# Expert biases of a mixture-of-experts layer: added at the begin of the expert loop in place of a block behind it

## The chip, the cores and the metric

One core of a Trainium2 chip. Its engines are TensorE (PE), VectorE (DVE), ScalarE (ACT), GpSimd (POOL) and SyncE (SP, which issues transfers); each has an instruction queue of its own, and they meet at semaphores. The metric is the device time of one execution in microseconds; the figure for a kernel is the median of several runs.

## The reference

One layer of an encoder over 1024 tokens of 1024 features (16 more meta tokens only serve the attention): normalisation, two groups of attention heads, an output projection and a residual sum, then a mixture of 32 experts, of which each token takes 4. The change is in that last part:

```python
logits = h @ w_router + b_router
top_val, top_idx = lax.top_k(logits, 4)
gates = softmax(top_val)
# for each chosen expert e of a token, with its gate:
y += gate * (clamped_swiglu(x @ w_mlp1[e] + b_mlp1[e]) @ w_mlp2[e] + b_mlp2[e])
h = h + y
```

All arithmetic is in float32. The bias part of the sum, gate times `b_mlp2[e]` over a token's four experts, is a product of a dense 1024x32 table of gates (28 zeros in each row) with the 32x1024 table `b_mlp2`.

## The kernel before, in words

The program is a row of blocks, with a barrier of all engines between two: projections, window attention, differential attention, `route`, `experts`, `combine`. Inside a block each engine's instructions run in the order in which they are written; a `wait_ge` holds back everything behind it on its engine.

`route` (L1075) goes over 8 tiles of 128 tokens. It stores the residual rows in the table `sum_dram` and the normalised rows in `v_dram` (both in device memory), picks four experts for each token, and scatters each pick's row number and gate into `slot_dram`, ordered by expert. `gates` holds the gates, 128 x 8 tiles x 4; `chosen` holds, for each tile and pick, a row of 32 with a one at the expert (L1291). At the start it also fills the 256 spare rows of `sum_dram` from the input (L1171), a transfer from memory to memory.

`experts` (L1445) loops over jobs. A job is one expert with up to 256 of its rows. It has three bodies (`turn`, L1509): for one half of 128 rows, for one half and a few more, for two halves. SyncE loads the expert's weights in 12 pieces of 1 MB, six ahead (`load`, L1534). ScalarE rounds a piece to a high part, VectorE subtracts that to get a low part (`split`, L1646 and L1756), and TensorE makes three products of each. GpSimd gathers the rows of the next job (L1579), TensorE turns them (`transpose_x0`, L1897), and at a job's end GpSimd adds its rows, scaled by the gates, to `sum_dram` (L1624: a scatter that accumulates). Ahead of the loop stand the first gather, the transposes of its rows, and the splits of the first three pieces.

`combine` (L2023) comes behind the loop. SyncE loads the 1024 rows of `sum_dram` in nine pieces, ScalarE loads `b_mlp2` and an identity matrix, VectorE makes the dense table of gates out of `chosen` and `gates`, TensorE turns it (L2070), ScalarE copies it to SBUF, TensorE multiplies it with `b_mlp2` (L2077: 16 products of 128x512, each of which the profile shows as two records), VectorE adds each tile to the rows (L2095), and ScalarE stores them in the output (L2062).

Of the kernel before, what the change touches and what calls it, by code (L numbers as in the profile page):

```python
# [18 lines left out]
F32 = mybir.dt.float32  # L19
# [3 lines left out]
ALU = mybir.AluOpType  # L23
# [3 lines left out]
P = 128  # L27
# [1047 lines left out]
def route(nc, a, mixed, gates, jobs, chosen, sum_dram, v_dram, slot_dram, weights):  # L1075


    with ExitStack() as ctx:
# [22 lines left out]
        idf = sb("idf", [P, 8])  # L1101
# [132 lines left out]
        def _(dve):  # L1234
# [46 lines left out]
            def choose(u):  # L1281
# [7 lines left out]
                step(dve.tensor_copy(idf[:, :], idx[:, :]))  # L1289
                for k in range(TOP_K):  # L1290
                    ins = dve.tensor_scalar(chosen[:, u, k, :], cst[:, C_EXP:C_EXP + N_EXP], idf[:, k:k + 1], None, ALU.is_equal)  # L1291
                step(ins)
                dve.tensor_reduce(sel[:, :], chosen[:, u, :, :].rearrange("p k e -> p e k"), AX.X, ALU.add).then_inc(sel_done, 1)

            def place(u):
# [7 lines left out]
                for k in range(TOP_K):  # L1303
                    step(dve.tensor_tensor_reduce(junk[:, :], chosen[:, u, k, :], pos[:, :], 1.0, 0.0, ALU.mult, ALU.add,
                                                  dst[:, u, k:k + 1]))
# [139 lines left out]
def experts(nc, a, jobs, v_dram, slot_dram, sum_dram):  # L1445
# [3 lines left out]
    with ExitStack() as ctx:  # L1449
# [4 lines left out]
        RAW, SPL, AHEAD = 6, 4, 3  # L1454
# [19 lines left out]
        ident = sb("ident5", [P, P])  # L1474
        gl_ps = ps("gl_ps", [P, 2, 2, 512])
# [20 lines left out]
        passed = sem("wait_passed")  # L1496
# [12 lines left out]
        def turn(eng, op, j, *args):  # L1509
# [4 lines left out]
            with eng.Else():  # L1514
                with eng.If(both > 0):
                    op(j, "few", *args)
                with eng.Else():
                    op(j, "one", *args)

# [13 lines left out]
        def _(sp):  # L1533
# [34 lines left out]
            sp.wait_ge(b1_landed, n * 16 + 16)  # L1568
            sp.sem_inc(passed, 1)

        @block.gpsimd
        def _(pool):
# [30 lines left out]
            gather(0)  # L1603
            n = job_count(pool)
# [33 lines left out]
        def _(act):  # L1638
# [96 lines left out]

            keep_x0(0)
# [8 lines left out]
        def _(dve):  # L1745
# [137 lines left out]

            keep_x0(0)
# [7 lines left out]
        def _(pe):  # L1892
# [122 lines left out]
            pe.wait_ge(const_landed, 16)  # L2015
# [4 lines left out]

def combine(nc, a, gates, chosen, sum_dram, out):  # L2023


    with ExitStack() as ctx:  # L2026
        sb = lambda n, s, d=F32: ctx.enter_context(nc.sbuf_tensor(n, s, d))
        sem = lambda n: ctx.enter_context(nc.semaphore(n))
        h2 = sb("h2_in", [P, NT, D])
        b2 = sb("b2", [N_EXP, D])  # L2030
        ident = sb("ident6", [P, P])
        dense = sb("dense", [P, NT, N_EXP])
        gt = sb("gates_t", [N_EXP, NT * P])
        gt_ps = ctx.enter_context(nc.psum_tensor("gt_ps", [N_EXP, 2, 512], F32))
        b_ps = ctx.enter_context(nc.psum_tensor("b_ps", [P, 3, 2, 512], F32))
        pieces = [(t, 0, D) for t in range(NT - 1)] + [(NT - 1, 0, D // 2), (NT - 1, D // 2, D)]
        NQ = len(pieces)
        y_sem = [sem(f"yk_landed{i}") for i in range(NQ)]
        o_sem, dense_done = sem("out_stored"), sem("dense_done")
        small_in, gt_ready, gt_copied, b_ready = sem("small_landed"), sem("gates_turned"), sem("gates_copied"), sem("b_ready")  # L2040
        based, scaled = sem("sum_begun"), sem("choice_scaled")
        block = ctx.enter_context(nc.Block())

        def load(eng, i):
            t, n0, n1 = pieces[i]
            eng.dma_start(h2[:, t, n0:n1], sum_dram[t * P:(t + 1) * P, n0:n1]).then_inc(y_sem[i], 16)

        @block.sync
        def _(sp):
            for i in range(NQ):  # L2050
                load(sp, i)

        @block.scalar
        def _(act):
            act.dma_start(b2[:, :], a["b_mlp2"][0]).then_inc(small_in, 16)  # L2055
            act.dma_start(ident[:, :], a["consts"][:, C_ID:C_ID + P]).then_inc(small_in, 16)
            act.wait_ge(gt_ready, 1)
            act.copy(gt[:, :], gt_ps[:, :, :].rearrange("e b n -> e (b n)")).then_inc(gt_copied, 1)  # L2058
            for i, (t, n0, n1) in enumerate(pieces):
                act.wait_ge(y_sem[i], 16)  # L2060
                act.wait_ge(based, i + 1)
                act.dma_start(out[0, t * P:(t + 1) * P, n0:n1], h2[:, t, n0:n1]).then_inc(o_sem, 16)  # L2062
            act.wait_ge(o_sem, 16 * NQ)

        @block.tensor
        def _(pe):
            pe.wait_ge(small_in, 32)
            pe.wait_ge(dense_done, TOP_K)
            for t in range(NT):
                ins = pe.transpose(gt_ps[:, t // 4, (t % 4) * P:(t % 4 + 1) * P], dense[:, t, :], ident[:, :])  # L2070
            ins.then_inc(gt_ready, 1)
            pe.wait_ge(gt_copied, 1)
            for t in range(NT):
                if t >= 3:
                    pe.wait_ge(based, t - 2)
# [100 lines left out]
```

## Time and profile before

| | |
|---|---|
| median of three runs | 2551.15 us (2548.8 to 2552.63) |
| the profiled execution's own time | 2551.15 us |
| its span | 2549.5 us |
| TensorE busy | 2318.1 us, 91% of the span |
| VectorE, ScalarE, GpSimd busy | 1846.9, 1475.4, 450.9 us |
| mean granted clock of TensorE, of its full speed | 0.955 |
| experts | about 887 to 2504 us |
| `combine` | about 2508 to the end |

The span runs from the first to the last event of the profiled execution. "Busy" leaves out register, branch, semaphore and transfer-issuing instructions; those stand in the timeline with a q behind the engine's name (SPq, ACTq), as does an engine's sequencer (PEq). PEld is TensorE's loading of weights. In brackets behind a row stands the idle time of its engine just before, and what ended it. The clock of a window is the share of TensorE's full 2.4 GHz that was granted; 0.50 is 1.2 GHz.

### The profile page before, as it was taken

Reading aid. Unit: us, or ns where it says so; the run is one execution under the profiler, and the core shown is the slowest. Engines: PE = TensorE matmul, PEld = TensorE weight load, DVE = VectorE, ACT = ScalarE, POOL = GpSimd, SP = SyncE. Lnnn points to the kernel's source line nnn. Section 1 sums busy time; section 2 is a strip of 40 time slices with the busy share of each in tenths; the row PEclk is TensorE's granted clock in tenths of the full one; section 3 lists DMA queues with packets and bytes.
Section 4 is the critical chain, followed back from the end, with each engine's and each line's share of the span. In section 5 each row is a group of like instructions: output and inputs, shape, how many; then the busy total and the mean of one; then the engine's idle time right before and its main releaser. Section 6 shows DMA issues by size and latency. Waiting matters only on the chain. (4 is left out here: it accounts for less than half of the span.)

```text
span 2549.5 us, 35078 instructions
## 1 busy us (share of the span) xinstructions
PE 2318.1 (91%) x10673; PEld 1731.6 (68%) x10674; DVE 1846.9 (72%) x2397; ACT 1475.4 (58%) x1730; POOL 450.9 (18%) x517
## 2 busy tenths in 40 slices
PE   6999698999979569999899989999999998998995
PEld 5778565555548457777778767777777777777772
DVE  4576456999956468787876778777877778788872
ACT  4232355888834257676664566656666566677661
POOL 0133000111102212121111212112111121122210
PEclk9999798999989779999999999999999999999995
DMA  4243802332016299898986789987988779899985
GB/s 154 70 126 92 179 10 82 67 67 59 9 62 108 61 343 368 273 367 283 374 300 224 254 277 343 320 269 259 326 310 291 250 257 366 295 320 391 358 287 183
DMA packets 257890, 575.88 MB, mean 226 GB/s; under 512 B 24976, under 2 KB 57104, under 8 KB 253568
## 3 DMA queue, kind: packets, MB, share of 16 engines
q1 hardware_dynamic: 235232, 518.14, 58.7%
q0 software_dynamic: 21088, 52.30, 9.2%
q10 hardware_dynamic: 1488, 4.39, 0.4%
q8 instruction: 46, 0.75, 0.1%
q14 instruction: 36, 0.29, 0.0%
HBM read 532.44 MB, written 61.19 MB: 233 GB/s over the span
## 5 line engine op out<-in xcount | busy, mean ns | idle before, releaser
L1758 DVE TENSOR_TENSOR wlo<-raw,whi 128x2048 fp32r<-128x2048 f32 x387 | 879.8, 2289 | 258.1 <-ACT whi L1650 251.5
L1650 ACT CAST whi<-raw 128x2048 fp32r<-128x2048 f32 x387 | 729.8, 1910 | 186.6 <-PE gl_ps L1929 140.4
L1931 PE MATMUL gl_ps<-whi,xt_hi 128*128 128x512 f32 x1056 | 419.3, 397 | 37.5 <-PEq L1975 23.7
L1933 PE MATMUL gl_ps<-whi,xt_lo 128*128 128x512 f32 x1056 | 413.2, 391 | 0.0
L1932 PE MATMUL gl_ps<-wlo,xt_hi 128*128 128x512 f32 x1056 | 413.0, 391 | 0.0
L1931 PEld LDWEIGHTS gl_ps<-whi,xt_hi 128*128 128x128 f32 x1056 | 199.2, 189 | 89.3 <-issue 24.6
L1933 PEld LDWEIGHTS gl_ps<-whi,xt_lo 128*128 128x128 f32 x1056 | 199.2, 189 | 42.9
L1932 PEld LDWEIGHTS gl_ps<-wlo,xt_hi 128*128 128x128 f32 x1056 | 199.5, 189 | 39.9
L1931 PE MATMUL y_ps<-whi,ht_hi 128*128 128x512 f32 x512 | 212.3, 415 | 0.0
L1933 PE MATMUL y_ps<-whi,ht_lo 128*128 128x512 f32 x512 | 206.6, 403 | 0.0
L1932 PE MATMUL y_ps<-wlo,ht_hi 128*128 128x512 f32 x512 | 206.5, 403 | 0.0
L1579 POOL DMA_INDIRECT xg<-v_dram,idn x67 | 98.8, 1475 | 497.6 <-PE t_ps L1901 463.4
L720 DVE CUSTOM_DVE_ANT_0 e<-s_ps,zero,meta_nm 128x1024 f32<-128x1024 f32 x128 | 163.5, 1278 | 11.7 <-DVE dsb L735 9.6
L1624 POOL DMA_INDIRECT sum_dram<-ys,idc x64 | 102.2, 1597 | 389.8 <-ACT ys L1694 306.2
L1929 PE MATMUL gl_ps<-wlo,xt_hi 128*64 128x512 f32 x416 | 164.6, 396 | 0.0
L1928 PE MATMUL gl_ps<-whi,xt_hi 128*128 128x512 f32 x416 | 162.4, 390 | 0.0
L648 ACT ACTIVATE e<-e,nm 128x1040 f32<-128x1040 f32 x128 | 149.1, 1165 | 8.7 <-DVE nm L720 7.7
L833 PE MATMUL o_ps<-pt,v_all 128*64 128x512 f32 (+1 forms) x288 | 138.9, 605 | 0.0
L484 PE MATMUL pp<-w_in_hi,ut_hi 128*128 128x512 f32 (+3 forms) x344 | 132.4, 385 | 2.4 <-DVE ut_lo L345 2.4
L485 PE MATMUL pp<-w_in_lo,ut_hi 128*128 128x512 f32 (+3 forms) x344 | 129.3, 376 | 0.0
L486 PE MATMUL pp<-w_in_hi,ut_lo 128*128 128x512 f32 (+3 forms) x344 | 128.2, 373 | 0.0
L1933 PEld LDWEIGHTS y_ps<-whi,ht_lo 128*128 128x128 f32 x512 | 100.3, 196 | 22.6
(268 smaller groups left out, 3783.7 us busy)
## 6 DMA issues: line engine op xcount, KB each, us to landing
raw<-in_w_mlp SPq DMA_DIRECT2D x390, 1024.0 KB, 6.3
b<-in_b_mlp SPq DMA_DIRECT2D x33, 1024.0 KB
k_st<-qk_dram SPq DMA_DIRECT2D x32, 260.0 KB, 7.5
xs<-in_x SPq DMA_DIRECT2D x16, 512.0 KB, 5.5
w_in_raw<-in_w_in SPq DMA_DIRECT2D x32, 256.0 KB, 3.2
q_st<-qk_dram SPq DMA_DIRECT2D x32, 256.0 KB, 6.7
qk_dram<-qk_hi SPq DMA_DIRECT2D x24, 256.0 KB, 2.4
qk_dram<-qk_lo SPq DMA_DIRECT2D x24, 256.0 KB, 2.9
```

Of the source, the lines that this page charges most:

```text
L484: pe.matmul(out, ut_hi[:, k, cols(i)], whi[:, s, 0:w], start=(k == 0), stop=False)
L485: pe.matmul(out, ut_hi[:, k, cols(i)], wlo[:, s, 0:w], start=False, stop=False)
L648: act.activation(e[:, n % 2, i, :], e[:, n % 2, i, :], ACT.Exp, bias=nm[:, k:k + 1], scale=-1.0, accum_out=total[:, n % 16, i:i + 1]).then ...
L720: dve.tensor_tensor_reduce(e[:, n % 2, i, 0:SEQ], S(i), zero[:, :], -1.0, meta_nm[:, (n // NT) % 2, at:at + 1], ALU.add, ALU.min, nm[:, k: ...
L833: ins = pe.matmul(o_ps[DV:P, :], vt, pt[0:r, g % 2, c, :], start=(c == 0), stop=(c == 8), skip_group_check=True)
L1650: act.copy(whi[:, k % SPL, :], raw[:, k % RAW, :]).then_inc(hi_done, 1)
L1758: dve.tensor_tensor(wlo[:, k % SPL, :], raw[:, k % RAW, :], whi[:, k % SPL, :].bitcast(F32), ALU.subtract).then_inc(lo_done, 1)
L1928: ins = pe.matmul(bank, xh[:, 1, kc, :], hi, start=start, stop=stop, skip_group_check=True)
L1929: ins = pe.matmul(bank[0:FEW], xh[:, 1, kc, 0:FEW], lo, start=False, stop=stop, skip_group_check=True)
L1931: pe.matmul(bank, xh[:, half, kc, :], hi, start=start, stop=False, skip_group_check=True)
L1932: pe.matmul(bank, xh[:, half, kc, :], lo, start=False, stop=False, skip_group_check=True)
L1933: return pe.matmul(bank, xl[:, half, kc, :], hi, start=False, stop=stop, skip_group_check=True)
```

## The change

`combine` is gone. Its products now run in `experts`, ahead of the loop, and their result is added to `sum_dram` there:

- `route` keeps the number of each picked expert in a small table, `picks` (128 x 8 x 4); `chosen` is now 128 x 4 x 32, written anew for each tile.
- SyncE's first three transfers in `experts` are the identity matrix, the numbers 0 to 31, and `b_mlp2`; the six weight pieces follow.
- VectorE makes the dense table in three instructions on 1024 elements each: compare the 32 picks of a row with the 32 numbers, multiply by the gates, sum over the four picks.
- TensorE turns it, ScalarE copies it into `lin`, and TensorE makes the 16 products, tile by tile into two pairs of banks that the loop uses later. ScalarE copies each tile to one of four buffers (`stage`), and GpSimd adds it to `sum_dram` by an accumulating transfer of 0.5 MB.
- TensorE waits for all eight copies before it turns the first gathered rows. GpSimd waits for all eight additions before its loop.
- Behind the loop SyncE waits for the last scatters, copies `sum_dram` to the output in four transfers of 1 MB, and waits for these.

```diff
-def route(nc, a, mixed, gates, jobs, chosen, sum_dram, v_dram, slot_dram, weights):
+def route(nc, a, mixed, gates, picks, jobs, sum_dram, v_dram, slot_dram, weights):
...
-                step(dve.tensor_copy(idf[:, :], idx[:, :]))
+                step(dve.tensor_copy(picks[:, u, :], idx[:, 0:TOP_K]))
...
 # experts, SyncE
-            load(0, e0)
-            load(1, e0)
             sp.dma_start(ident[:, :], a["consts"][:, C_ID:C_ID + P]).then_inc(const_landed, 16)
-            for k in range(2, RAW):
+            sp.dma_start(numbers[:, :], a["consts"][:, C_EXP:C_EXP + N_EXP]).then_inc(const_landed, 16)
+            sp.dma_start(b2[:, :], a["b_mlp2"][0]).then_inc(const_landed, 16)
+            for k in range(RAW):
                 load(k, e0)
...
+            for half in range(2):
+                sp.wait_ge(y_stored[half], n * 16)
             sp.sem_inc(passed, 1)
+            for i in range(4):
+                r = slice(i * SEQ // 4, (i + 1) * SEQ // 4)
+                sp.dma_start(out[0, r, :], sum_dram[r, :]).then_inc(out_stored, 16)
+            sp.wait_ge(out_stored, 64)
...
 # experts, GpSimd, ahead of the loop
             keep(idc, idn, idx_kept)
+            for t in range(NT):
+                pool.wait_ge(b_copied, t + 1)
+                pool.dma_start(sum_dram[t * P:(t + 1) * P, :], stage[:, t % STAGE, :], accum_op=ALU.add
+                               ).then_inc(b_stored[t % STAGE], 16)
...
             gather(0)
+            for i in range(STAGE):
+                pool.wait_ge(b_stored[i], 16 * (NT // STAGE))
...
 # experts, ScalarE, ahead of the loop
+            act.wait_ge(gt_ready, 1)
+            act.copy(lin[0:N_EXP, :, :], t_ps[0:N_EXP, :, :]).then_inc(gt_copied, 1)
+            for t in range(NT):
+                act.wait_ge(b_ready, t + 1)
+                if t >= STAGE:
+                    act.wait_ge(b_stored[t % STAGE], 16 * (t // STAGE))
+                act.copy(stage[:, t % STAGE, :].rearrange("p (c n) -> p c n", n=512), bias_banks(t)).then_inc(b_copied, 1)
             keep_x0(0)
...
 # experts, VectorE, ahead of the loop
+            dve.wait_ge(const_landed, 48)
+            dve.tensor_tensor(share, numbers[:, :].unsqueeze(1).broadcast_to((P, NT * TOP_K, N_EXP)), each(picks), ALU.is_equal
+                              ).then_inc(share_done, 1)
+            dve.wait_ge(share_done, 1)
+            dve.tensor_tensor(share, share, each(gates), ALU.mult).then_inc(share_done, 1)
+            dve.wait_ge(share_done, 2)
+            dve.tensor_reduce(dense, share.rearrange("p (t k) e -> p t e k", k=TOP_K), AX.X, ALU.add).then_inc(dense_done, 1)
             keep_x0(0)
...
 # experts, TensorE, ahead of the loop
-            pe.wait_ge(const_landed, 16)
+            pe.wait_ge(const_landed, 48)
+            pe.wait_ge(dense_done, 1)
+            for t in range(NT):
+                ins = pe.transpose(t_ps[0:N_EXP, t // 4, (t % 4) * P:(t % 4 + 1) * P], sg[:, 0, t * N_EXP:(t + 1) * N_EXP], ident[:, :])
+            ins.then_inc(gt_ready, 1)
+            pe.wait_ge(gt_copied, 1)
+            for t in range(NT):
+                if t >= 2:
+                    pe.wait_ge(b_copied, t - 1)
+                for c in range(2):
+                    ins = pe.matmul(bias_banks(t)[:, c, :], lin[0:N_EXP, t // 4, (t % 4) * P:(t % 4 + 1) * P],
+                                    b2[:, 512 * c:512 * c + 512], start=True, stop=True)
+                ins.then_inc(b_ready, 1)
+            pe.wait_ge(b_copied, NT)
             transpose_x0(0)
...
-def combine(nc, a, gates, chosen, sum_dram, out):
...
```

TensorE from the begin of `experts` to the branch into the loop, before (L1901 is `transpose_x0`, L1507 reads the number of jobs, L1504 a job's kind):

```order
L1891 UNCONDITIONAL_BRANCH
L1901 MATMUL t_ps<-ident,xg 128x128 x8
L1507 TENSOR_LOAD jobs
L1507 ISA x2
L2018 UNCONDITIONAL_BRANCH
L2018 ISA
L1504 TENSOR_LOAD jobs
L1504 ISA x2
L1512 COMPARE_AND_BRANCH
```

and with the change, up to the same transposes (L2057 turns the gates, L2064 are the products, in pairs by tile):

```order
L1930 UNCONDITIONAL_BRANCH
L2057 MATMUL t_ps<-ident,sg 32x128 x8
L2064 MATMUL y_ps<-b,lin 128x512 x2
L2064 MATMUL gl_ps<-b,lin 128x512 x2
L2064 MATMUL y_ps<-b,lin 128x512 x2
L2064 MATMUL gl_ps<-b,lin 128x512 x2
L2064 MATMUL y_ps<-b,lin 128x512 x2
L2064 MATMUL gl_ps<-b,lin 128x512 x2
L2064 MATMUL y_ps<-b,lin 128x512 x2
L2064 MATMUL gl_ps<-b,lin 128x512 x2
L1940 MATMUL t_ps<-ident,xg 128x128 x8
```

Eight transposes and 16 products now stand ahead of the transposes of the first gathered rows.

SyncE behind the loop, before (L1568 waits for the last weight pieces, L2046 loads the residual rows in the next block):

```order
L1556 COMPARE_AND_BRANCH
L1567 ISA
L1568 ISA
L1449 UNCONDITIONAL_BRANCH
L2048 UNCONDITIONAL_BRANCH
L2046 DMA h_in<-sum_dram 128x1024 x7
L2046 DMA h_in<-sum_dram 128x512 x2
L2026 UNCONDITIONAL_BRANCH
```

and with the change:

```order
L1566 COMPARE_AND_BRANCH
L1577 ISA
L1578 ISA
L1584 DMA out_h<-sum_dram 16x16384 x4
L1450 UNCONDITIONAL_BRANCH
```

The copy to the output, each of its transfers as 16 runs of 64 KB, stands in the same block; the branch into the next block and that block's nine loads are gone.

## Rows read from the trace of the kernel before

**Rows 1.** The chain of waits at the end: start, duration (us), what.
```profile
2509.36 5.49 DMA ident<-in_consts
...
2514.89 1.90 PE gt_ps L2070 x8
...
2517.87 27.68 PE b_ps L2077 x32
```

**Rows 2.** Timeline of the end, all engines: start, duration, what, [idle before <-releaser].
```profile
2496.55 1.57 POOL L1624 DMA_INDIRECT sum_dram<-ys,idc  x1 [0.30 <-issue]
2503.83 0.19 POOL L1585 COPY idc<-idm 128x2 uint32<-128x2 uint32 x1 [5.70 <-DMA sum_dram<-ys,idc]
...
2508.61 4.36 SPq L2046 DMA_DIRECT2D h_in<-sum_dram  x9
...
2514.89 1.89 PE L2070 MATMUL gt_ps<-ident,dense 128*32 128x128 f32 x8 [22.46 <-DMA ident<-in_consts]
2516.82 1.00 ACT L2058 COPY gates_t<-gt_ps 32x1024 f32<-32x1024 f32 x1 [23.09 <-PE gt_ps L2070]
...
2523.07 24.29 ACTq L2062 DMA_DIRECT2D out_h<-h_in  x9
...
2545.65 1.28 DVE L2095 TENSOR_TENSOR h_in<-h_in,b_ps 128x512 f32<-128x512 f32 x2 [2.19 <-PE b_ps L2077]
```

**Rows 3.** Windows: us; busy of PE, PEld, DVE, ACT, POOL; clock; DMA share; GB/s.
```profile
901.00:916.00 15.00, 1.97 (x9) 1.60 (x9) 7.92 (x4) 9.59 (x6) 2.68 (x2) 0.50 1.03 376
916.00:2493.00 1577.00, 1486.77 (x6736) 1172.71 (x6736) 1236.53 (x981) 1011.39 (x819) 305.43 (x284) 0.98 0.89 307
2493.00:2508.50 15.50, 0.00 (x0) 0.00 (x0) 1.35 (x1) 0.73 (x2) 3.50 (x4) 0.59 0.40 68
2508.50:2549.50 41.00, 29.56 (x40) 11.48 (x40) 12.54 (x16) 1.00 (x1) 0.00 (x0) 0.50 0.54 210
```

**Rows 4.** Timeline of the experts' begin, all engines, as in rows 2.
```profile
888.87 1.00 SPq L1540 DMA_DIRECT2D raw<-in_w_mlp  x2
...
889.91 0.50 SPq L1552 DMA_DIRECT2D ident<-in_consts  x1
...
901.49 1.94 PE L1901 MATMUL t_ps<-ident,xg 128*128 128x128 f32 x8 [23.71 <-DMA xg<-v_dram,idn]
...
903.47 1.01 ACT L1675 CAST xt_hi<-t_ps 128x1024 fp32r<-128x1024 f32 x1 [33.23 <-PE t_ps L1901]
904.38 5.50 ACT L1650 CAST whi<-raw 128x2048 fp32r<-128x2048 f32 x3
904.51 1.22 DVE L1817 TENSOR_TENSOR xt_lo<-t_ps,xt_hi 128x1024 fp32r<-128x1024 f32 x1 [23.30 <-ACT xt_hi L1675]
906.31 6.70 DVE L1758 TENSOR_TENSOR wlo<-raw,whi 128x2048 fp32r<-128x2048 f32 x3 [0.57 <-ACT whi L1650]
...
915.98 0.79 PE L1931 MATMUL gl_ps<-whi,xt_hi 128*128 128x512 f32 x1 [12.55 <-PEq L1975]
```

**Rows 5.** Waits of TensorE over the whole span: total us, times, longest.
```profile
PE gl_ps L1931 <- PEq L1975: 23.7, 2, 12.5
```

**Rows 6.** Timeline at the other entry into that loop body.
```profile
1472.64 0.79 PE L1931 MATMUL gl_ps<-whi,xt_hi 128*128 128x512 f32 x1 [11.16 <-PEq L1975]
```

**Rows 7.** VectorE groups by form: busy us, mean ns of one.
```profile
L2095 DVE TENSOR_TENSOR h_in<-h_in,b_ps 128x1024 f32<-128x1024 f32 x7 | 8.5, 1221 | 23.5 <-PE b_ps L2077 23.5
...
L1250 DVE TENSOR_REDUCE hs<-hsq 128x8 f32<-128x512 f32 x8 | 5.5, 686 | 0.3
L1293 DVE TENSOR_REDUCE sel<-chosen 128x32 f32<-128x128 f32 x8 | 3.0, 380 | 0.3
```

**Rows 8.** DMA issues: KB each, median us from issue to landing.
```profile
out_h<-h_in ACTq DMA_DIRECT2D x7, 512.0 KB, 2.6
...
sum_dram<-ys,idc POOLq DMA_INDIRECT x64, 9.2
...
b<-in_b_mlp ACTq DMA_DIRECT2D x1, 128.0 KB, 4.0
```

**Rows 9.** DMA queues, 715 to 760 us: packets, MB, share of 16 engines.
```profile
q0 software_dynamic: 112, 1.31, 6.9%
...
sum_dram<-in_x POOLq DMA_DIRECT2D x1, 7.8
```

**Rows 10.** DMA queues, 2490 to 2508 us.
```profile
q0 software_dynamic: 432, 1.05, 35.3%
```

**Rows 11.** DMA in 40 slices of 2508 to 2550 us.
```profile
GB/s 0 78 285 316 388 412 414 425 425 414 414 396 224 0 0 355 144 0 246 254 0 152 347 0 47 421 31 0 367 133 0 250 250 0 152 347 0 236 263 0
```

More of the change, by code:

```diff
@@ L1441, in _, with experts @@
             pe.matmul(r_ps[0:1, 128 + 2 * NJ:128 + 3 * NJ], ec[:, 2:3], ej[:, 2, :], start=True, stop=True).then_inc(cnt_ready, 1)
-def experts(nc, a, jobs, v_dram, slot_dram, sum_dram):
+def experts(nc, a, gates, picks, jobs, v_dram, slot_dram, sum_dram, out):
     with ExitStack() as ctx:
@@ L1474, in experts @@
         ident = sb("ident5", [P, P])
+        numbers = sb("numbers", [P, N_EXP])
+        b2 = sb("b2", [N_EXP, D])
+        stage = sb("bias_rows", [P, STAGE, D])
         gl_ps = ps("gl_ps", [P, 2, 2, 512])
@@ L2019, in _ @@
                 turn(pe, body, j)
-def combine(nc, a, gates, chosen, sum_dram, out):
[L2026 to L2075, printed above, removed]
-                for c in range(2):
-                    ins = pe.matmul(b_ps[:, t % 3, c, :], gt[:, t * P:(t + 1) * P], b2[:, 512 * c:512 * c + 512],
-                                    start=True, stop=True)
-                ins.then_inc(b_ready, 1)
-        @block.vector
-        def _(dve):
-            for k in range(TOP_K):
-                g = gates[:, :, k:k + 1].broadcast_to((P, NT, N_EXP))
-                if k == 0:
-                    dve.tensor_tensor(dense[:, :, :], chosen[:, :, 0, :], g, ALU.mult).then_inc(dense_done, 1)
-                else:
-                    dve.tensor_tensor(chosen[:, :, k, :], chosen[:, :, k, :], g, ALU.mult).then_inc(scaled, 1)
-                    dve.wait_ge(scaled, k)
-                    dve.wait_ge(dense_done, k)
-                    dve.tensor_tensor(dense[:, :, :], dense[:, :, :], chosen[:, :, k, :], ALU.add).then_inc(dense_done, 1)
-            for i, (t, n0, n1) in enumerate(pieces):
-                dve.wait_ge(y_sem[i], 16)
-                dve.wait_ge(b_ready, t + 1)
-                dve.tensor_tensor(h2[:, t, n0:n1], h2[:, t, n0:n1], b_ps[:, t % 3, :, :].rearrange("p b n -> p (b n)")[:, n0:n1],
-                                  ALU.add).then_inc(based, 1)
@@ L2105, in build @@
     with nc.sbuf_tensor("gates", [P, NT, TOP_K], F32) as gates, nc.sbuf_tensor("jobs", [1, 4, NJ], I32) as jobs, \
-            ExitStack() as whole:
+            nc.sbuf_tensor("picks", [P, NT, TOP_K], F32) as picks:
         with ExitStack() as late:
@@ L2110, in build @@
                 project(nc, a, v_all, qk_dram)
-                chosen = whole.enter_context(nc.sbuf_tensor("chosen", [P, NT, TOP_K, N_EXP], F32, side="right"))
                 mixed = late.enter_context(nc.sbuf_tensor("mixed", [P, NT, D], F32, side="right"))
@@ L2116, in build @@
                 attend_diff(nc, a, v_all, mixed, qk_dram, stacks, weights)
-            route(nc, a, mixed, gates, jobs, chosen, sum_dram, v_dram, slot_dram, weights)
-        experts(nc, a, jobs, v_dram, slot_dram, sum_dram)
-        combine(nc, a, gates, chosen, sum_dram, out)
+            route(nc, a, mixed, gates, picks, jobs, sum_dram, v_dram, slot_dram, weights)
+        experts(nc, a, gates, picks, jobs, v_dram, slot_dram, sum_dram, out)
 def rope_table():
```

20 lines of the change are left out of this document (14 added, 6 removed).

## The prediction

> **What bounds the kernel now.** I read the page first, then the chain of waits at the end, the timeline of the last 60 us, and the timeline of the experts' begin. The long stretch between, 916 to 2493 us, is not touched: its loop runs the same instructions at a clock of 0.98, with TensorE busy 1486.77 of 1577 us [rows 3]. What can change is how much later that loop starts, and how long the kernel goes on after its last scatter.
>
> The end reads like this. The last scatter of the loop is issued at 2496.55 us, and GpSimd, which waits for its landing, goes on at 2503.83 [rows 2]. Then a new block starts. VectorE, ScalarE and the DMAs get its operands, TensorE turns the gates (1.9 us), ScalarE copies them (1.0 us), and 16 products run as 32 records in 27.68 us, at a clock of 0.50 for the whole block [rows 1 to 3]. The chain of waits lies on those 27.68 us. The loads of the residual rows finish under them, and additions and stores follow each tile; the span ends at 2549.5 us. So everything behind 2503.7 us, 45.8 us, is tail.
>
> The begin: TensorE transposes the first gathered rows at 901.49 us, when the gather has landed; ScalarE and VectorE then split rows and weights; and the first product of the loop starts only at 915.98 [rows 4]. Its operands were there earlier: the first of the three 2.2 us subtractions that start at 906.31 is over at 908.5. What it waited for is TensorE's own sequencer (PEq), 12.5 us, in a total of 23.7 us for two such entries into this loop body [rows 5]; the other entry cost 11.16 [rows 6].
>
> **What goes.** The whole block behind the loop goes: the barrier, 32 matmul records, nine loads, nine additions and nine stores. That removes the 45.8 us between the last scatter's landing and the end.
>
> **What comes at the end.** SyncE itself waits for both scatters, and then issues four transfers of 1 MB each from memory to memory, 4.19 MB. No barrier stands ahead of them. The trace has one transfer of that kind: the 1 MB that fills the spare rows of sum_dram. With a 0.26 MB clearing of another table it is the whole work of the software queue between 715 and 760 us: 1.31 MB in 6.9% of 45 us, which is 3.1 us of all 16 engines, or 422 GB/s [rows 9]. At that rate 4.19 MB take 9.9 us. Issue to landing of a lone store is 2.6 us [rows 8], most of which stands once around the four: 12.5 us together, and 0.3 us from there to the end of the span, as after the last store now. The bounds: 11.3 us if only half of the 2.6 is left over; and 31.2 us if the four go one after another at the 7.8 us that the 1 MB took from issue to landing [rows 9]. I take 12.5 because the loads of the same rows moved at up to 425 GB/s [rows 11], so that two rows agree on the pace.
>
> In sentences of its own, a rule that speaks against this: the Trainium skill, DMA: Bandwidth & Descriptors, section Latency and other measured facts, gives 207 to 214 GB/s in each direction for copies between two tensors in HBM where nothing disturbs them. The one copy in this trace has 422 GB/s by its packets, but it is short, so it can't exclude that rule; by it my estimate of the copy would be 20 us and the kernel about 10 us longer than my sum. It is weighed as a mechanism among the rivals.
>
> **What comes at the begin.** The bias products now stand ahead of the first transposes on TensorE, and their copies ahead of the first splits on ScalarE; so they are on the path. Step by step:
> - SyncE issues three small loads first, from 888.87 on, where it now issues a weight load [rows 4]. Three at about 0.5 us each, as the identity matrix takes now [rows 4]; the last, issued at about 889.9, lands after 4.0 us as the same table does now [rows 8]: 893.9. The weight loads start 1.4 us later, which costs nothing: they land long before the first split, which now comes 28 us later.
> - VectorE: two operations on 128x1024 at 1.22 us and one reduction of 1024 elements [rows 7]. The reduction of 512 takes 0.69, and one with a strided inner axis 0.38 for 128; twice the first is 1.4, eight times the second 3.0; I take 1.5, near the bigger tile. Ready at 897.9.
> - TensorE turns the gates 1.9 us, ScalarE copies 1.0 [rows 2]: 900.8.
> - The same 16 products: 27.7 us [rows 1], at half clock as now: 928.5. They don't wait: a tile takes 27.68 / 8 = 3.46 us, ScalarE's copy of a tile 1.0, and two pairs of banks alternate.
> - The last copy, 1.0 us: 929.6. Only then may the transposes of the first rows start, because ScalarE has to leave the banks. They start at 901.49 now: 28.1 us later.
>
> Of the 28.1 us the code wait of 12.5 us can give something back, since it hides the splits now. If all of that wait vanished but for the data, the first product would come 7.0 us after the transposes' begin (908.5 - 901.49) and not 14.5: a shift of 20.6. If nothing changes, 28.1. The other entry into the body cost 11.16 with other traffic around it [rows 6], 1.3 less. I take that: a shift of 26.8 us.
>
> The additions into sum_dram, eight of 0.52 MB, stand on GpSimd's queue ahead of the next index load, the next gather, and the loop. Those are needed only when the first job is nearly done, so a delay like TensorE's costs nothing. Their pace: the last two scatters, 1.05 MB, took 35.3% of 18 us, 6.4 us, of all engines [rows 10], or 3.2 us a tile; the products deliver one in 3.46. They keep up, and the fifth copy, the first to reuse a buffer, has over 10 us in hand against the 9.2 us landing of a scatter [rows 8]. If they did not, ScalarE would wait for a buffer and TensorE behind it: at twice 3.2 us a tile the eighth copy would come some 3 us later. Costed at nothing; the cover is those 10 us.
>
> In the routing stage the change only narrows one cast and lets one small table be reused by an engine that works in order: nothing.
>
> **The sum.** 2549.5 - 45.8 + 26.8 + 12.5 + 0.3 = 2543.3 us of span, 6.2 us less. The profiled execution took 2551.15 us, which is also the median of the runs shown, so the time is 2545 us. Its own range: 20.6 to 28.1 at the begin and 11.3 to 14 at the end give 2538 to 2548.
>
> **The rivals.**
> - The copy runs at half the pace, because reading and writing go through the same memory and share what a load alone gets. Then 8.39 MB go at the 425 GB/s of [rows 11]: 19.7 us, and 22.3 with the rest: 9.8 more than in the sum, 2555 us, no change. For it: every other transfer of this kernel touches memory on one side only. Against it: the packet times of [rows 9]. Chance 0.22. This is what the skill's rule above would come to.
> - The code wait is hidden: TensorE waits 30 us ahead of the loop, the weights have landed, and the engines' queues are emptier when it branches. Shift 20.6: 2539 us. For it: the DMA share was 1.03 when it took 12.5 us [rows 3, 5]. Against it: the other entry, 11.16. Chance 0.12.
> - Slower: the four transfers don't overlap, each taking the 7.8 us of issue to landing of [rows 9], on SyncE's queue at the very end, where nothing hides them. 31.2 us and not 12.5: 2564 us, 13 us slower. It decides from 24 us on, 6 us a megabyte. For it: the 7.8 us is the only duration of such a transfer. Against it: the packets of that transfer filled 3.1 us, not 7.8. Chance 0.08.
> - The clock rises in the bias products, which work without a pause: 13.8 us less, 2531 us. Against it: the same 16 products ran at 0.50 to their end [rows 3]. Chance 0.06. (The Trainium skill, TensorE: The HAM clock gate, section Part 1, says that sustained matmul activity releases the throttle; the rows at 0.50 disagree for these products of 32 rows, and what the loop does at 0.98 agrees.)
>
> **How the numbers follow.** The forecast has 0.52. About 0.2% is what a measurement of this kernel can tell from no change, 5.1 us: faster is below 2546.1, slower above 2556.2. Two thirds of the forecast's own range lie below 2546.1 (0.34), and with the hidden code wait (0.12) and the clock (0.06) faster is 0.52. The half-paced copy is mostly no change, and a third of the forecast's case with it: 0.38. Slower is 0.10: the serial copy, and the half-paced copy with the full shift and more. The range 2537 to 2556 leaves out the clock, the serial copy and the outer ends of two cases.
>
> **What would show it.** Right: the 32 records between about 901 and 929 us at a clock of 0.50; the first product of the loop near 943, with PEq named ahead of it; a loop of the same length; the first transfer of the copy within a microsecond of the last scatter's landing; the end some 13 us behind that landing. The forecast is wrong if the copy takes over 15 us, if the products wait for ScalarE or for a buffer, or if the first product starts before 940.

## The result and the profile after

| | before | after |
|---|---|---|
| median, same session | 2551.3 us (2548.8 to 2552.63) | 2535.16 us (2532.85 to 2536.37) |
| ratio, 95% interval | | 0.9937 [0.992, 0.9954] |
| span of the profiled execution | 2549.5 us | 2531.2 us |
| its own time | 2551.15 us | 2532.85 us |

The change takes 16 us off. The forecast was 6 us, and the median lies 1.8 us below the range. The profiled execution of after is its fastest, 2.3 us below its median; the account below is made between the two profiled spans, which are 18.3 us apart.

The begin of `experts` in after, from the timeline (start, duration, engine, line, what, and in brackets the idle time before and its releaser):

```profile
888.40 0.43 SPq L1562 DMA_DIRECT2D b<-in_b_mlp  x1
...
890.61 1.23 DVE L1917 TENSOR_TENSOR hh<-numbers,picks 128x1024 f32<-128x1024 f32 x1 [9.49 <-DMA b<-in_b_mlp]
...
893.13 1.92 DVE L1922 TENSOR_REDUCE sg<-hh 128x256 f32<-128x1024 f32 x1
...
895.20 1.86 PE L2057 MATMUL t_ps<-ident,sg 128*32 128x128 f32 x8 [17.50 <-DVE sg L1922]
...
897.10 1.00 ACT L1759 COPY lin<-t_ps 32x1024 f32<-32x1024 f32 x1 [26.93 <-PE t_ps L2057]
...
898.15 3.78 PE L2064 MATMUL y_ps<-b,lin 32*128 32x512 f32 x4 [1.09 <-ACT lin L1759]
...
926.93 1.97 PE L1940 MATMUL t_ps<-ident,xg 128*128 128x128 f32 x8 [1.10 <-ACT bias_rows L1764]
...
940.12 0.79 PE L1970 MATMUL gl_ps<-whi,xt_hi 128*128 128x512 f32 x1 [11.23 <-PEq L2014]
```

The chain is the forecast one, link by link: the load of `b_mlp2`, three operations on VectorE, the turned gates, ScalarE's copy, the products, the transposes of the first rows, and TensorE's sequencer ahead of the first product of the loop. The transposes come 25.4 us later than in [rows 4], the first product 24.1 us later.

Windows of after (us; busy of PE, PEld, DVE, ACT, POOL; granted clock; DMA share; GB/s): the products, the loop, and the copy.

```profile
898.00:926.00 28.00, 27.67 (x32) 10.46 (x32) 0.00 (x0) 7.32 (x9) 6.07 (x7) 0.50 1.07 292
...
940.00:2505.00 1565.00, 1483.15 (x6736) 1170.05 (x6736) 1235.77 (x981) 1010.83 (x819) 302.71 (x284) 0.99 0.90 309
...
2516.00:2531.20 15.20, 0.00 (x0) 0.00 (x0) 0.00 (x0) 0.00 (x0) 0.12 (x1) 0.50 0.81 276
```

The 32 records take 27.67 us at a clock of 0.50, as the same products did behind the loop in [rows 1, 3]. The loop's work on TensorE is nearly the same too, 6736 records in both and 1486.77 us busy before, 1483.15 after. But the time around that work is not the same. The waits of TensorE in after (total us, times, longest), in answer to [rows 5]:

```profile
PE gl_ps L1970 <- PEq L2014: 11.2, 1, 11.2
```

Before had two such waits, 23.7 us; after has one. The missing one is that of [rows 6]. The scatters around that place, GpSimd's timeline of before:

```profile
1461.84 1.62 POOL L1624 DMA_INDIRECT sum_dram<-ys,idc  x1 [17.64 <-ACT ys L1694]
...
1514.79 1.61 POOL L1624 DMA_INDIRECT sum_dram<-ys,idc  x1 [5.59 <-ACTq L1708]
```

and of after:

```profile
1486.40 1.63 POOL L1646 DMA_INDIRECT sum_dram<-ys,idc  x1 [17.59 <-ACT ys L1716]
...
1530.55 1.61 POOL L1646 DMA_INDIRECT sum_dram<-ys,idc  x1 [5.72 <-ACTq L1730]
```

These rows are the first scatters of the 11th and the 12th of the 32 pairs, one pair a job. The interval is 52.95 us before and 44.15 after; this interval alone gives 8.8 us. I call it the 12th interval below, since it ends with the 12th pair. The wait of [rows 6] falls into it: it stands at the 12th job, which three of the expected texts call the 13th.

The end of after, in answer to [rows 2]:

```profile
2508.98 1.58 POOL L1646 DMA_INDIRECT sum_dram<-ys,idc  x1 [0.30 <-issue]
2515.81 0.18 POOL L1601 COPY idc<-idm 128x2 uint32<-128x2 uint32 x1 [5.25 <-DMA sum_dram<-ys,idc]
2515.84 2.49 SPq L1584 DMA_DIRECT2D out_h<-sum_dram  x4
```

SyncE issues the copy when the scatter lands, and nothing else runs then. From there to the end of the span it is 15.4 us.

The account, in spans:

| stretch | before | after | difference | forecast |
|---|---|---|---|---|
| up to the first product of the loop | 915.98 | 940.12 | +24.1 | +26.8 |
| from there to the issue of the last scatter | 1580.57 | 1568.86 | -11.7 | 0 |
| its landing, as GpSimd sees it | 7.28 | 6.83 | -0.5 | 0 |
| from there to the end | 45.67 | 15.39 | -30.3 | -33.0 |
| sum | | | -18.3 | -6.2 |

The second row, the loop, is the miss. Its 11.7 us are 8.8 in the 12th interval, 1.3 between the first product and the first scatter (42.36 us against 41.01), and 1.6 spread over the other intervals. Without it the change would be worth 6.6 us (18.3 less 11.7), close to the 6.2 of the forecast.

### The profile page after: what moved, and what is told of

The parts are those of the page before. It is cut to its first block and busy times, and to the rows that moved or that the text cites. A ratio compares the mean times of both kernels' runs of the same rounds, so it can differ in the third digit from the quotient of the medians.

```text
span 2531.2 us, 35042 instructions
## 1 busy us (share of the span) xinstructions
PE 2316.3 (92%) x10673; PEld 1730.1 (68%) x10674; DVE 1838.2 (73%) x2384; ACT 1483.4 (59%) x1738; POOL 456.9 (18%) x525
## 5 line engine op out<-in xcount | busy, mean ns | idle before, releaser
L1970 PE MATMUL gl_ps<-whi,xt_hi 128*128 128x512 f32 x1056 | 418.3, 396 | 26.7 <-DVE wlo L1787 14.9
L648 ACT ACTIVATE e<-e,nm 128x1040 f32<-128x1040 f32 x128 | 149.1, 1165 | 10.6 <-DVE nm L720 9.5
L1970 PEld LDWEIGHTS y_ps<-whi,ht_hi 128*128 128x128 f32 x512 | 100.3, 196 | 21.8
```

What stands on the lines that cost most here:

```text
L648: act.activation(e[:, n % 2, i, :], e[:, n % 2, i, :], ACT.Exp, bias=nm[:, k:k + 1], scale=-1.0, accum_out=total[:, n % 16, i:i + 1]).then ...
L1970: pe.matmul(bank, xh[:, half, kc, :], hi, start=start, stop=False, skip_group_check=True)
```

## The experiments

Fifteen more kernels ran. The first question was the loop's 11.7 us, the second the begin's 24, the third the copy's 15.

### Is it the place of the code that makes the wait?

PEq is TensorE's sequencer, so the wait that went is one for instructions. The loop's instructions are the same in both kernels, but they lie 81 instructions later in after's program. Theory A: that shift alone removes the wait. Its rival: the wait went because the jobs now run 24 us later against the weight loads, or because `combine` is gone. A semaphore increment that nobody waits for moves the code behind it; what it costs in time stands behind the table. I put such increments into both kernels, behind `route`, at the begin of `experts` or at the very start of the program.

```diff
 # e1_before_pad: before, end of route       e5_before_shift: before, start of the program
+            for _ in range(81):
+                pe.sem_inc(pad, 1)
 # e2_after_pad: after, 95 at the end of route and 80 at the begin of experts
 # e6_after_shift: after, 175 at the start of the program
 # e14_before_256, e15_before_128: before, at the start; e16_after_256: after, at the start
```

> The kernel before, with 81 empty semaphore increments on TensorE at the end of route (51 ns each, 4.1 us, while TensorE waits for the barrier anyway): the loop's code then stands at the same place as in the changed kernel. Theory A (the 11.2 us wait of TensorE's sequencer at the 13th job goes away because the code stands elsewhere): that wait is gone, the loop is 9 to 12 us shorter, 2540 to 2542 us. Theory B (the wait depends on what the DMA queues carry at that moment, which the change moved in time): the wait stays, 2551 us.

> The changed kernel, with 175 empty increments on TensorE (95 at the end of route, 80 at the experts' begin, both while it waits): the loop's code stands at the place of the kernel before plus one full block of 256 instructions. Theory A: a wait of about 11 us comes back inside the loop, 2543 to 2547 us. Theory B: nothing changes, 2535 us.

> The kernel before, with 81 empty increments on TensorE at the program's very begin, where it waits 15 us for its first rows: only the place of all later code moves, by 81 instructions, to where the changed kernel has its loop. Theory A (the wait at the 13th job hangs on where the loop's code stands): that wait is gone, the loop is 9 to 11 us shorter, and nothing else moves: 2541 to 2543 us beside about 2552 of before. Theory B (DMA traffic at that moment): 2551 to 2553 us.

> The changed kernel, with 175 empty increments on TensorE at the program's very begin: the loop's code stands one block of 256 instructions behind its place in the kernel before. Theory A: the wait at the 13th job is back, 2544 to 2546 us. Theory B: 2535 us. With padding that costs nothing this is also the time that the change has when the code's place gives it nothing: my forecast of 2545 us was for that case.

> The kernel before with 256 semaphore increments ahead of TensorE's first instruction, so that its loop's code lies 256 instructions later. Only the interval between the 11th and the 12th pair of scatters is read (53.0 us in before, 44.1 in after), not the time, since the start is put off by some 18 us. Theory B (what decides is the place of the loop's code within a block of 256 instructions): the wait is there as in before, 53 to 54 us. Rival D (what decides is the place in some other measure, such as the distance from the program's begin): 44 us at this shift just as well as at 81.

> The kernel before with 128 such increments, half a block. Shifts of 0 and 175 have the wait at the 12th pair, 81 has not. Theory B has 81 without and 175 with the wait, so the wait comes back at some shift between these: 128 is forecast to have it (53 to 54 us), with no more than 0.6 for that. Rival D says nothing definite here. Either answer halves the stretch of places without the wait.

> The kernel after with 256 such increments, so that its loop lies 81 + 256 instructions behind that of before. Theory B: no wait at the 12th pair, 44 us, as in after. Rival D: the wait may come back, 53 us, as it does at a shift of 175.

In the last three texts the theory of the place is called B, and its rival D; in the four ahead of them it is A, and B is the rival. The last two count a shift of 175 from after. Counted from before, as in this table, it is 81 + 175 = 256, so that e2, e6 and e14 all stand at 256. The kernels e14 to e16 ran once each; only their traces are read.

| kernel | place of the loop, from before | 12th interval, us | first to last pair of scatters, us | time, ratio to before |
|---|---|---|---|---|
| before | 0 | 53.0 | 1536.3 | |
| e1_before_pad | 81 | 44.1 | 1526.1 | 2547.95, 0.9978 [0.9969, 0.9987] |
| e5_before_shift | 81 | 44.2 | 1528.4 | 2545.59, 0.9972 [0.9961, 0.9983] |
| after | 81 | 44.1 | 1525.9 | 2535.16, 0.9937 [0.992, 0.9954] |
| e15_before_128 | 128 | 44.0 | 1527.9 | 2548.0 (one run) |
| e2_after_pad | 256 | 53.4 | 1538.2 | 2556.25, 1.0011 [1.0002, 1.002] |
| e6_after_shift | 256 | 53.3 | 1538.3 | 2558.81, 1.0027 [1.0017, 1.0036] |
| e14_before_256 | 256 | 53.1 | 1536.5 | 2575.27 (one run) |
| e16_after_256 | 337 | 44.0 | 1529.0 | 2560.09 (one run) |

Theory A holds in all of them: the interval has two values, 9 us apart, and which one it has follows the place and nothing else, neither the kernel nor the moment. Before loses the wait by 81 idle instructions, and after gets it back by 175. The wait list of e14 (before, 256 later; total us, times, longest):

```profile
PE gl_ps L1935 <- PEq L1979: 24.0, 2, 12.5
```

and of e15 (before, 128 later):

```profile
PE gl_ps L1935 <- PEq L1979: 12.5, 1, 12.5
```

Two waits at 256 as at 0, one at 128 as at 81. My lean for 128 was the wait, and it was a miss. That 337 goes with 81, and 256 with 0, fits a period of 256 instructions.

The DMA view shows the instructions themselves. Queues in before, 1455 to 1485 us, around the wait (packets, MB, share of 16 engines):

```profile
q8 instruction: 4, 0.07, 1.2%
```

In after the same stretch, 1480 to 1510 us, has no row of that queue at all. In e14 (1480 to 1512) the row is there again:

```profile
q8 instruction: 4, 0.07, 1.1%
```

So at the old place four packets of 16 KB of code (0.07 MB / 4) are fetched at that entry into the body, and at the new place none. But a place without the wait need not be one without fetches. In e15, at the same entry (1455 to 1490 us):

```profile
q8 instruction: 2, 0.03, 0.3%
```

And from 1120 to 2500 us in before, then in e15:

```profile
q8 instruction: 9, 0.15, 0.0%
...
q8 instruction: 6, 0.10, 0.0%
```

In that stretch e2, e6 and e14, all at 256, have nine packets as before has; after, e1, e5 (81) and e16 (337) have none, so there the loop ran most of its time without fetching code. At 128 code was fetched, and no such wait came of it. What the engine keeps and what it fetches again, and why that goes by the place, was not worked out.

The Trainium skill, Runtime: NRT & Kernel Launch, section Instruction fetch mechanics, says that instructions come in blocks of 16 KiB, 256 instructions, and that a taken branch to a target outside the blocks at hand waits for a fetch. The packet size and the period agree with that. The same section calls the cost of crossing a block's edge mostly hidden and gives no cost for such a branch; here the wait was 11.16 us of TensorE [rows 6].

The times of e1, e2, e5 and e6 missed their expectations upwards, by 3 to 13 us. For three of them the traces name the main reason: the increments cost time where they stand. In e6 TensorE's first product comes at 27.83 us instead of 15.75, 12.1 us later, and in e2 the first scatter comes 10.6 us later. In e1 the first product of the loop comes 4.7 us later than in before, in e5 only 0.6 later:

```profile
920.71 0.79 PE L1934 MATMUL gl_ps<-whi,xt_hi 128*128 128x512 f32 x1 [12.81 <-PEq L1978]
...
916.54 0.79 PE L1935 MATMUL gl_ps<-whi,xt_hi 128*128 128x512 f32 x1 [12.61 <-PEq L1979]
```

So e5 is the kernel in which little but the place moved. It was 6.4 us faster than before by the medians (2545.59 against 2552.0 of its session), and the stretch between its scatters 7.9 us shorter, where 9 to 11 were expected; the loop varies by more than that rest without such an edit, as e12 and e13 show further below. Times of such kernels can't price the wait; the intervals can.

### Can the other code wait be avoided by the order of the bodies?

The remaining wait stands at the first entry into the loop. The kernel after with its three bodies written in the opposite order, so that the one for two halves comes last:

```diff
 # e7_one_first
-            with eng.If(both > 1):
-                op(j, "two", *args)
+            with eng.If(both < 1):
+                op(j, "one", *args)
...
-                with eng.If(both > 0):
+                with eng.If(both < 2):
...
-                    op(j, "one", *args)
+                    op(j, "two", *args)
```

> The changed kernel with the three loop bodies written in the other order on every engine: that for one half, which the first job takes, stands right behind the branch. Theory A (TensorE waits for code that stands 1264 instructions behind the branch): the 11.2 us at the first job are gone, and the first product comes when its operands are there, about 934.5 us and not 940.1: 2529 to 2530 us, if no other entry gets a wait. Rival G (the wait is for something else that this entry needs): 2535 us.

Measured: 2536.14 us, 0.9934 [0.9921, 0.9947], no gain. Waits of TensorE in e7:

```profile
PE gl_ps L1970 <- PEq L2014: 7.8, 2, 4.5
```

The wait of 11.2 us ahead of the loop is gone: the first product comes at 935.45, near the 934.5 of theory A, and the first scatter 3.8 us earlier (977.34). But two smaller waits came in the loop, and the stretch from the first to the last pair of scatters is 1534.0 us instead of 1525.9. The order moves the fetches about; it does not remove them: the instruction queue moved 42 packets in e7 and 41 in after, over the whole execution.

### What sets the 24 us at the begin?

The prediction's rival said that the products could run at the full clock. To get at it, the products were made over 128 rows, with `b_mlp2` four times in `b2` and zeros in the added rows of `lin`: the same sums.

```diff
 # e3_after_k128
-            sp.dma_start(b2[:, :], a["b_mlp2"][0]).then_inc(const_landed, 16)
+            for i in range(P // N_EXP):
+                sp.dma_start(b2[i * N_EXP:(i + 1) * N_EXP, :], a["b_mlp2"][0]).then_inc(const_landed, 16)
...
+            dve.memset(lin[:, :, :], 0.0).then_inc(share_done, 1)
...
-                    ins = pe.matmul(bias_banks(t)[:, c, :], lin[0:N_EXP, t // 4, (t % 4) * P:(t % 4 + 1) * P],
+                    ins = pe.matmul(bias_banks(t)[:, c, :], lin[:, t // 4, (t % 4) * P:(t % 4 + 1) * P],
```

> The changed kernel with the bias products over 128 rows and not 32 (the table loaded four times, the gates of the other 96 rows zero): the same instructions, and three more small loads ahead. Theory C (the clock stays at half because the products fill a quarter of the array's rows): the clock rises in them, the 27.4 us become about 15, 2522 to 2525 us. Rival D (the clock does not follow the rows): 27.4 us stay at half clock, 2536 to 2537 us with the three loads.

A window of e3 inside the products (columns as above):

```profile
905.00:912.00 7.00, 7.00 (x17) 3.06 (x16) 0.00 (x0) 3.69 (x4) 2.98 (x4) 0.95 1.08 371
```

The clock rises to 0.95, where the same seven microseconds of after have 0.50. And yet the time is 2537.2 us, 0.9938 [0.9924, 0.9952]: nothing gained. By the time alone it would look like theory D, whose clock does not rise; by the clock it is theory C. The timeline of TensorE in e3 shows what came in place of the products:

```profile
917.58 3.78 PE L2066 MATMUL y_ps<-b,lin 128*128 128x512 f32 x4 [3.77 <-ACT bias_rows L1765]
...
925.31 1.09 PE L1942 MATMUL t_ps<-ident,xg 128*128 128x128 f32 x8 [1.45 <-ACT bias_rows L1765]
...
941.44 0.79 PE L1972 MATMUL gl_ps<-whi,xt_hi 128*128 128x512 f32 x1 [15.04 <-PEq L2016]
```

TensorE waits for ScalarE, and ScalarE for a buffer whose accumulating transfer has not landed, by its wait list:

```profile
ACT bias_rows L1765 <- DMA sum_dram<-bias_rows: 9.8, 4, 5.1
```

With a tile done faster than the transfers take it, four buffers are too few; the cover that the prediction named, 10 us, was real only at half clock. Six buffers, two of them lent by tables of the loop that are idle then (VectorE waits for their transfers before it writes them in the loop):

```diff
 # e9_k128_six, on top of e3
+        def bias_rows(t):
+            i = t % SIX
+            if i < STAGE:
+                return stage[:, i, :]
+            return (hh, sg)[i - STAGE][:, :, :].rearrange("p c n -> p (c n)")
```

> The bias products over 128 rows as in the k128 run, and the bias rows in six buffers instead of four (two of them the gate-up stage's own, idle at the begin), so that only the last two tiles wait for an accumulating transfer. Theory G (at the begin the accumulating transfers, about 3.2 us a tile, set the end of the products once these are fast): the x0 transposes come about 6 us earlier than the 925.3 of the k128 run, the first loop product at about 935 instead of 941, and the time is 2529 to 2532. Rival H (the code wait at the loop's first body ends when the begin's DMA traffic thins out, not a fixed time after the branch): the transposes come earlier, but the code wait grows from 15 to about 20 us, the first product stays near 940, and the time stays at 2535 to 2538.

TensorE in e9:

```profile
920.11 1.97 PE L1952 MATMUL t_ps<-ident,xg 128*128 128x128 f32 x8 [2.85 <-ACT bias_rows L1772]
936.89 0.79 PE L1982 MATMUL gl_ps<-whi,xt_hi 128*128 128x512 f32 x1 [14.80 <-PEq L2026]
```

The transposes come 5.2 us earlier than in e3 and the first product 4.6 us: theory G, and not H, since the code wait stayed at 15 us. Against after the transposes are 6.8 us earlier and the first product 3.2, because the code wait took 14.80 here and 11.23 there; with the DMA share of 925 to 940 us at 1.05 instead of 0.80. Why it is longer was not tried. The share alone does not settle it: e11, further below, has after's begin and a share of 0.81 there, and waited 13.8 us (total us, times, longest):

```profile
PE gl_ps L1977 <- PEq L2021: 13.8, 1, 13.8
```

The time of e9 is 2532.48 us, 0.9918 [0.9904, 0.9932], half a microsecond above what G expected. The last scatter is issued 3.2 us earlier than in after, and the median is 3.4 us below that of e11 of the same session, whose begin is after's. It beats both kernels by the medians; against after, the intervals of the ratios overlap.

### What sets the 15 us of the copy?

The prediction took 9.9 us for the bytes. The DMA line of after's end, 2508 to 2532 us in 40 slices, seems to have gaps between four rounds (then the queue's row: packets, MB, share of 16 engines):

```profile
DMA  0096999999940009500093000930009700000000
GB/s 0 0 123 96 191 218 212 198 218 205 212 75 0 0 0 1529 218 0 0 0 1638 109 0 0 0 1638 109 0 0 0 1529 218 0 0 0 0 0 0 0 0
...
q1 hardware_dynamic: 128, 4.19, 51.1%
```

Three edits tried what makes them: runs of 8 KB instead of 64, eight transfers of 4 KB rows, and two queues.

```diff
 # e4_copy_rows: each quarter as 128 runs of 8 KB
 # e8_copy_4k
+            rows = lambda ap: ap.rearrange("(p n) d -> p n d", n=8)
+            for i in range(8):
+                sp.dma_start(rows(out[0, :, :])[:, i, :], rows(sum_dram[0:SEQ, :])[:, i, :]).then_inc(out_stored, 16)
 # e11_two_queues: SyncE issues quarters 0 and 2, ScalarE waits for the scatters too and issues 1 and 3
```

> The changed kernel with each 1 MB transfer of the final copy cut into 128 runs of 8 KB and not 16 runs of 64 KB. Theory E (the copy's 13 us are four rounds of one long run on each engine, with gaps between rounds): shorter runs pipeline, the copy takes about 11 us, 2533 us. Rival F (reading and writing memory limit the pace): the same or a little slower, 2535 to 2537 us.

> The changed kernel with the final copy as eight transfers of 128 rows of 4 KB each, the rows eight apart, so that no two runs are joined. Theory E (rounds of one 64 KB run on each engine leave gaps, since the copy moves 4.19 MB in 13 us): short runs pipeline, about 11 us, 2532 to 2534 us. Rival F (reading and writing memory limit the pace): 2535 to 2537 us or slower.

> The kernel after, but two of the four quarters of the last copy are issued by ACT and two by SP, so that two queues hold them. Theory Q (a queue works its transfers off one after the other, and the gaps in the DMA line between the four rounds are idle): 15.5 us from the last scatter's landing to the end becomes about 11 to 12, the time 2531 to 2532. Rival M (16 engines or the memory limit 4.19 MB read and written at about 330 GB/s each way, whatever the queues): still 15 to 16 us, 2534 to 2537.

e4 took 2535.77 us, 0.9939 [0.9926, 0.9953], and says nothing: its packets in the trace are as big as before, 64 KB, so nothing was changed in the transfer. It serves as a repeat of after. In e8 the packets did change. DMA of e8, 2505 to 2536 us, in 40 slices:

```profile
DMA  8320000009699999710077999999999999983000
GB/s 349 138 95 0 0 0 0 0 0 106 95 201 211 196 159 211 153 21 0 0 106 185 412 402 365 233 370 333 365 296 359 354 365 365 407 333 159 5 0 0
```

There are no gaps now, and the copy takes as long as before, from its issue at 2519.35 to the end at 2534.8, 15.5 us (2535.82 us, 0.9938 [0.9926, 0.995], as rival F said). The queue's row of e8, 2518 to 2536 us:

```profile
q1 hardware_dynamic: 1152, 4.19, 69.0%
```

That is 12.4 us of all 16 engines, and in after it was 12.3 (51.1% of 24 us). So the gaps in after's line were no idle time: the line counts a packet in the slice in which it starts, whence the 1529 to 1638 GB/s, and a packet of 64 KB took 3.1 us (12.3 us over four rounds), as long as a round. Theory E was built on a misread line. Two queues change nothing either: e11 issues at 2520.47 and ends at 2535.8, 15.3 us (2535.86 us, 0.9928 [0.9915, 0.9942]). Theory M holds against Q. One more run leaves out half of the copy:

```diff
 # e13_copy_half
-            for i in range(4):
+            for i in range(2):
```

> The kernel after, with two of the four quarters of the last copy left out (the rows 512 to 1023 of the output are not written). It sizes the copy's term. From the last scatter's landing to the end the kernel after takes 15.4 us for 4.19 MB. Theory M (the time is set by the bytes, at the pace that the four rounds 3.1 us apart show, 340 GB/s): 6.2 us less, 9.2 us, the time 2529 to 2530. Rival S (a fixed start of a transfer between two tables in memory is most of what the forecast missed, and the bytes go at the 422 GB/s of the small copy): 5.0 us less, 10.4 us or more, 2530.5 to 2531.5.

The end of e13, timeline; its span ends at 2527.4 us:

```profile
2518.48 0.19 POOL L1601 COPY idc<-idm 128x2 uint32<-128x2 uint32 x1 [5.54 <-DMA sum_dram<-ys,idc]
2518.51 1.23 SPq L1584 DMA_DIRECT2D out_h<-sum_dram  x2
```

8.9 us for half the bytes, against 15.4 for all (2528.62 us, 0.9908 [0.9891, 0.9925], a little below what M said). The difference, 6.5 us, is nearer to M's 6.2 than to S's 5.0. For 2.10 MB it is 323 GB/s, read and written at the same time; what is left over, 2.4 us, is the fixed part, if the time is a fixed part and a pace. Eight traces with the whole copy in one queue and 64 KB packets have 14.9 to 15.6 us from its issue to the end, so that the pace lies between 316 and 353 GB/s. So the bytes set the copy: 13.0 us, where the prediction had 9.9. The Trainium skill, DMA: Bandwidth & Descriptors, section Latency and other measured facts, has 207 to 214 GB/s each way for copies between two tables in device memory, in tiles of 128 runs of 16 KB; the measured 323 lies above it, and between it and the 422 that I took. Whether memory or the 16 DMA engines set it stays open.

### Both edits together

> Both edits together (bias products over 128 rows with six buffers; the last copy from two queues). The two places are 1500 us apart, so by either theory the gains add: 2525 to 2528 by G and Q, 2535 to 2538 by H and M, between them with one of each.

e12 is e9 with e11's two queues: 2532.76 us, 0.9918 [0.9904, 0.9931], as e9 alone. From the issue of its copy at 2514.73 to the end at 2530.2 it is 15.5 us. G and M, as in the single runs. Its first product comes 4.2 us earlier than in e9 (932.69), but its stretch between the scatters is 1531.9 us, 5.9 more than in e9, though TensorE's code stands at the same place.

## Why the prediction was wrong

- **The step that failed** is in the part on what bounds the kernel: "The long stretch between, 916 to 2493 us, is not touched: its loop runs the same instructions". The instructions are the same, and their work on TensorE nearly is; the place of the code is not, and it decides whether an entry into a body in mid-loop waits for code. A change of the loop's length was put at nothing, and it was -11.7 us. The row that could have warned was in hand: the prediction used the wait of [rows 6] only as a price for the other entry, and did not ask whether an edit ahead of the loop could remove or add one. It was 11.7 us of the 12.1 by which the span's forecast was off. The 8.8 of the 12th interval are shown to be the place, by the intervals of seven more kernels. The other 2.9 are not explained, but they are less than the loop varies with its code at one place: at 81, the stretch between the scatters was 1525.9 us in after, 1529.6 in e13, whose edit stands behind the loop, and 1531.9 in e12. That the place made the change faster, and not slower, is luck: nobody chose it.
- **The begin**, mechanism right, 2.7 us too dear. The load of `b_mlp2` was issued at 888.40, where 889.9 was worked out, and landed 2.2 us after its issue, where 4.0 were taken from [rows 8]. VectorE's reduction took 1.92 us for the 1.5 taken. Products and transposes are as forecast, 27.67 us at 0.50. The code wait took 11.23, as the choice of [rows 6] said (11.16), not 12.5 and not nothing.
- **The copy**, mechanism right, 2.6 us too cheap: 13.0 us for the bytes and 2.4 around them, 15.4 with the end of the span, for the 12.8 of the sum. That is above the bounds of 11.3 to 14, and by the prediction's own sign (over 15 us) its copy was wrong. The pace was taken from two rows: a copy of 1 MB, and loads, which touch memory on one side only; by the same measure, the packets' time, the long copy had 341 GB/s (4.19 MB in 12.3 us) for the 422 taken. Why it is slower than the short one is open. The two terms' errors cancel by luck, so the sum without the loop would have held.
- **The additions** of the bias rows hid as forecast, at half clock: none of ScalarE's copies waited for a buffer in after. e3 shows that the cover ends where the products are faster.
- **The rivals.** The half-paced copy (19.7 us for the bytes) and the serial one (31.2) are refuted by the copy's 15.4 us. The clock did not rise in after, as forecast, and where e3 made it rise the 13.8 us that this rival promised were not there: accumulating transfers and the code wait took them. (The page beside that rival is the Trainium skill, TensorE: Matmul & The Clock Gate, section Part 1: The HAM clock gate, which says that sustained activity releases the throttle; the products of 128 rows at 0.95 agree, those of 32 rows at 0.50 do not.) The code wait was not hidden. No rival had a wait vanish inside the loop, which is why the range missed.

## What to carry to other kernels

Where TensorE's wait list names its sequencer (PEq) at the entry of a loop body, an edit ahead of that loop may add or remove such a wait by moving the code, here 9 us by 81 instructions; ask for it by the intervals between jobs and the instruction queue's packets in the DMA view, and put a bound for it into the range. A few idle instructions on that engine are a test of it that costs one run, and the interval is to be compared, not the time, because the idle instructions cost time themselves. Before a stage at half clock is made faster, look at what drains its buffers: here that was the next limit at once.

## What the runs showed of the hardware

- Code of the same loop, moved by 0 or 256 instructions, waits 11 to 12 us for code at one entry; moved by 81, 128 or 337 it does not. The instruction queue moves 16 KB a packet: four of them at that entry with the wait, two without it at 128, none at 81.
- A copy from memory to memory of 2.10 MB took 8.9 us and one of 4.19 MB 15.4, which is 3.1 us a megabyte (323 GB/s read and as much written) and 2.4 us; the longer one took as long with packets of 4 KB (15.5) as of 64 KB, and as long on two queues (15.3) as on one.
- Float32 products of 32 rows, back to back, ran at a granted clock of 0.50 for their whole 27.67 us, and those of 128 rows, from 900.8 us on, at 0.95 between 905 and 912 (e3).
- 175 semaphore increments at the start of TensorE's program put its first product off by 12.1 us; 81 of them by nothing to speak of, since it waits for its operands there (15.56 us in e5, 15.43 in before). Between 128 and 256 of them (20.66 and 40.46 us in e15 and e14) each took 0.15 us.
